# Two of a trunk kernel's products issued in halves of 256 tokens, each half with its own weight load

### What is the reference?

```python
def reference(x, ...):
    for l in range(DEPTH):                      # DEPTH = 2
        x = x + 0.5 * swiglu(rms_norm(x, norm_ffn1[l]), ffn1_w_gate[l], ffn1_w_up[l], ffn1_w_down[l])
        ...
        y_a = (jax.nn.gelu(yr) * hr) @ w_up_a[l]
        ...
        y_b = chunked_attention(qh, kh, vh, rel_table[l]) @ w_up_b[l]      # 1024 x 1024
        ...
        x = x + (gate_a * y_a + gate_b * y_b) @ w_out[l]                   # 1024 x 1024
        x = x + 0.5 * swiglu(rms_norm(x, norm_ffn2[l]), ffn2_w_gate[l], ffn2_w_up[l], ffn2_w_down[l])
    return x
```

### What does the change do?

The merge product's tiles 2 to 7 and all tiles of the output product keep their operands, banks and sums, but every matmul of 512 tokens becomes two of 256, each preceded by its own load of the same 128 x 128 weights. In the merge product (`by_halves`) the three matmuls of the first half come before the three of the second; in the output product (`by_weights`) the two halves follow each other for each of the three operand pairs.

```diff
+            def by_weights(b, w_hi, w_lo, x_hi, x_lo, start, stop):
+
+                for w, x_ in ((w_hi, x_lo), (w_hi, x_hi), (w_lo, x_hi)):
+                    for n in range(2):
+                        toks = slice(n * S // 2, (n + 1) * S // 2)
+                        ins = pe.matmul(ps[:, b, toks], w, x_[:, toks], start=start and w is w_hi and x_ is x_lo and not n,
+                                        stop=stop and w is w_lo and n == 1)
+                        if not begun[0]:
+                            ins.then_inc(chunk_begun, C.made(chunk_begun))
+                            begun[0] = True
+                return ins
+
+            def by_halves(b, w_hi, w_lo, x_hi, x_lo, start, stop):
+
+                for n in range(2):
+                    toks = slice(n * S // 2, (n + 1) * S // 2)
+                    ins = pe.matmul(ps[:, b, toks], w_hi, x_lo[:, toks], start=start and not n, stop=False)
+                    if not begun[0]:
+                        ins.then_inc(chunk_begun, C.made(chunk_begun))
+                        begun[0] = True
+                    pe.matmul(ps[:, b, toks], w_hi, x_hi[:, toks], start=False, stop=False)
+                    ins = pe.matmul(ps[:, b, toks], w_lo, x_hi[:, toks], start=False, stop=stop and n == 1)
+                return ins
+
...
-            def pair(groups, kt, banks, hi, lo, ready, wait, behind=None):
+            def pair(groups, kt, banks, hi, lo, ready, wait, behind=None, product=product):
...
                 for t in range(2, KD, 2):
-                    pair(G8, KD, (mix_bank(UB_T + t), mix_bank(UB_T + t + 1)), o_hi, o_lo, for_dve, False)
+                    pair(G8, KD, (mix_bank(UB_T + t), mix_bank(UB_T + t + 1)), o_hi, o_lo, for_dve, False,
+                         product=by_halves)
                 for t in range(0, KD, 2):
-                    pair(G8, KD, (mix_bank(OUT_T + t), mix_bank(OUT_T + t + 1)), m_hi, m_lo, for_dve, t == 0)
+                    pair(G8, KD, (mix_bank(OUT_T + t), mix_bank(OUT_T + t + 1)), m_hi, m_lo, for_dve, t == 0,
+                         product=by_weights)
```

### What does the profiler show before the change?

One profiled execution on the slowest core, in us unless ns is written; L12 is line 12 of the kernel. 1 busy time (PEld: TensorE's weight loads), 2 busy tenths in 40 slices (PEclk: granted clock), 3 DMA queues, 4 the chain that ended last, 5 costly groups with the idle time before them and its releaser, 6 DMA issues.

```text
span 2617.1 us, 31979 instructions
## 1 busy us (share of the span) xinstructions
PE 2602.7 (99%) x11804; PEld 2118.9 (81%) x11804; DVE 893.4 (34%) x1585; ACT 1117.8 (43%) x1635; POOL 1131.0 (43%) x478
## 2 busy tenths in 40 slices
PE   9999999999999999999999999999999999999999
PEld 7888887878877788888888888878888778888887
DVE  4223136751345332221132231458423453322210
ACT  5333235843546443332243332467445464433321
POOL 5444444455432344444444444444544324444443
PEclk9999999999999999999999999999999999999999
DMA  5333624423323223332333322243233222333322
GB/s 163 96 96 98 221 88 120 108 89 105 108 64 99 86 91 98 96 98 96 97 103 96 96 93 97 88 127 102 85 109 100 71 91 89 98 96 97 99 89 77
DMA packets 258614, 263.01 MB, mean 100 GB/s; under 512 B 9574, under 2 KB 243174, under 8 KB 258518
## 3 DMA queue, kind: packets, MB, share of 16 engines
q1 hardware_dynamic: 253178, 251.65, 31.2%
q10 hardware_dynamic: 5340, 10.02, 1.2%
HBM read 252.25 MB, written 10.57 MB: 100 GB/s over the span
## 4 chain that ended last, share of the span: by engine, by line
PE 95%; DVE 3%; ACT 1%; DMA 1%; issue 0%; SPq 0%; ACTq 0%; POOL 0%; DVEq 0%; POOLq 0%
PE ps L1382 29%; PE ps L1386 29%; PE ps L1387 29%; PE ps L1622 1%; PE ps L1680 1%; PE ps L1695 1%; PE ps L1640 1%; PE ps L1644 1%; PE ps L1645 1%; DVE scan L1195 1%; DVE scan L1187 1%; DVE u_parts L1160 0%; DVE scan L1192 0%; PE ps L1565 0%; PE ps L1569 0%; PE ps L1570 0%
## 5 line engine op out<-in xcount | busy, mean ns | idle before, releaser
L547 POOL TENSOR_TENSOR wlo<-raw,whi 128x1024 fp32r<-128x1024 f32 x466 | 1129.6, 2428 | 1464.7 <-ACT whi L571 1464.5
L1382 PE MATMUL ps<-h_lo,whi 128*128 128x512 f32 x2272 | 887.5, 391 | 4.8 <-DVE y L1127 4.6
L1387 PE MATMUL ps<-h_hi,wlo 128*128 128x512 f32 x2272 | 885.2, 390 | 0.0
L1386 PE MATMUL ps<-h_hi,whi 128*128 128x512 f32 x2272 | 885.1, 390 | 0.0
L571 ACT ACTIVATE whi<-raw 128x1024 fp32r<-128x1024 f32 x466 | 489.1, 1054 | 733.8 <-PE ps L1382 697.6
L1382 PEld LDWEIGHTS ps<-h_lo,whi 128*128 128x128 f32 x2272 | 427.2, 188 | 99.7 <-issue 10.6
L1387 PEld LDWEIGHTS ps<-h_hi,wlo 128*128 128x128 f32 x2272 | 427.0, 188 | 89.0
L1386 PEld LDWEIGHTS ps<-h_hi,whi 128*128 128x128 f32 x2272 | 427.2, 188 | 88.1
L1382 PE MATMUL ps<-act_lo,whi 128*128 128x512 f32 x704 | 274.0, 389 | 0.0
L1387 PE MATMUL ps<-act_hi,wlo 128*128 128x512 f32 x704 | 273.9, 389 | 0.0
L1386 PE MATMUL ps<-act_hi,whi 128*128 128x512 f32 x704 | 273.9, 389 | 0.0
(11 more groups left out here) (192 smaller groups left out, 2571.0 us busy)
## 6 DMA issues: line engine op xcount, KB each, us to landing
raw<-in_w_in SPq DMA_DIRECT2D x124, 512.0 KB
raw<-in_w_gate SPq DMA_DIRECT2D x88, 512.0 KB
raw<-in_w_up SPq DMA_DIRECT2D x88, 512.0 KB
raw<-in_w_down SPq DMA_DIRECT2D x80, 512.0 KB
rel_band<-rel_rows ACTq DMA_DIRECT2D x1, 8192.0 KB, 39.4
raw<-in_w_up_b SPq DMA_DIRECT2D x16, 512.0 KB
raw<-in_w_out SPq DMA_DIRECT2D x16, 512.0 KB
raw<-in_w_up_a SPq DMA_DIRECT2D x16, 384.0 KB
```

Of the source, the lines that this page charges most:

```text
L547: nc.gpsimd.tensor_tensor(wlo[:, s, :], raw[:, s, :], whi[:, s, :].bitcast(F32), ALU.subtract).then_inc(lo_made, 1)
L1382: ins = pe.matmul(ps[:, b, :], w_hi, x_lo, start=start, stop=False)
L1386: pe.matmul(ps[:, b, :], w_hi, x_hi, start=False, stop=False)
L1387: return pe.matmul(ps[:, b, :], w_lo, x_hi, start=False, stop=stop)
```

### How long did it take before?

| what | value |
|---|---|
| time, median of 3 runs | 2617.96 us (2617.94 to 2618.97) |
| span of the profiled execution | 2617.1 us |
| PE (matmul) busy | 2602.7 us, 99%, 11804 matmuls |
| PEld (weight load) busy | 2118.9 us, 81%, 11804 loads |
| ACT, POOL, DVE busy | 1117.8, 1131.0, 893.4 us |
| TensorE's granted clock | 9 (90% or more) in all 40 slices |
| share of the chain that ended last | PE 95%, DVE 3%, ACT 1%, DMA 1% |

### What happened to the run time?

Change in run time: +0.33%.

The changed kernel takes 2627.80 us (2626.90 to 2628.21, five runs) against 2618.73 us for the kernel before (five runs beside it): 9.1 us more, a ratio of 1.0033 with a 95% interval of 1.0020 to 1.0047. It is slower, by a third of a per cent.

A forecast was written before the change was run, and what follows sets the result against it. TensorE was taken to bound the kernel; 672 matmuls split into halves at 0.122 us each, 672 x (0.244 - 0.227), add 11 to 12 us, giving 2630 us, 2618.5 to 2655 in 8 of 10 cases.

The forecast's parts named there:

- That TensorE bounds the products and every added step reaches the end: Both products: no idle time before matmuls, chain of waits 95% PE, so any change of a matmul's step reaches the end.
- The count: Merge product's tiles 2 to 7 and output product, both layers: 288 + 384 = 672 matmuls of 512 become 1344 of 256.
- The step of a half: Both products: 0.122 us, 0.11 for the load and about 0.012 for the switch; 11 to 12 us more.
- The strongest rival: Both products: loads wholly hidden, 0.1135 us a half, time stays at 2618; within 0.2% was given 21%.
- The worse case: Both products: a load's full 0.188 us sets the step, 100 us more, 2718; no chance of its own given.
- The reading that two loads 0.11 us apart: Beginning of the merge product: a load occupies about 0.11 us; the rest of its recorded 0.19 is overlapping latency.

### Why was the prediction right?

**The main cause.** The kernel became 9.1 us slower, 2618.73 to 2627.80 us, because each matmul of these products, with the weight load that it brings, costs TensorE about 0.0133 us beside the tokens that it streams, and the change makes 672 more of them on an engine that never has time to spare there. A matmul of 512 tokens has a step of 0.2267 us from start to start, one of 256 a step of 0.1200. The difference is 0.1067 us for 256 tokens, so 0.0133 us is left that doesn't depend on tokens, and 672 x 0.0133 = 9.0 us. With the merge product alone in halves, 288 matmuls more, the kernel lost 3.4 us (interval 1.0 to 6.3; 3.8 by this count).

**That TensorE bounds the products and every added step reaches the end** was right. Neither product has idle time before its matmuls, before or after, and the two products together take 91.6 us in place of 87.2 in each layer, 8.9 us more in all; the span is 9.1 us longer.

**The count**, 672 matmuls of 512 tokens becoming 1344 of 256, was right: the page has 12476 matmuls after, 11804 before.

**The step of a half** was forecast as 0.122 us, which made 11 to 12 us more, 2630 us; it measured 0.120, which makes 9.0. The number was close, and what it was made of was wrong. It was taken as a load of 0.11 us and a switch of 0.012 on top, as if the load were the limit. With the products cut in quarters of 128 tokens, where the load is the limit, the step is 0.1116 us, switch included. So a half could go at 0.1116 if only loads counted, and goes at 0.120 because its own stream and the fixed cost take that long: 0.1067 + 0.0133. The switch has to be added to the stream, which it had been already at 512 tokens, and not to the load. Its size, 0.012, was nearly right; that the wrong sum came so near is luck of the size, since the stream of a half (0.1067) and a load (0.1116) happen to be almost equally long. For quarters the same sum, 0.122 for each piece, gives 672 x (4 x 0.122 - 0.2267), about 176 us, where 146.7 were lost.

**The strongest rival** was that loads are wholly hidden, so that a half costs half of 0.2267 and the time stays at 2618 us. It makes the same error from its other end. The loads are in fact hidden behind halves (0.1116 against 0.120), and the time rises all the same. Half of 0.2267 was the wrong price for a half, because the fixed part isn't halved.

**The worse case**, in which the recorded 0.188 us of a load sets the step and the kernel takes 2718 us, is excluded. Loads recorded as 0.19 us long begin every 0.120 us after the change and every 0.11 us with quarters. The reading that two loads 0.11 us apart at the beginning of the merge product show the load's real pace was right to 0.002 us.

**How near the edge the change stands.** With the same number of matmuls and loads, but cut as 384 and 128 tokens, the kernel loses 40.0 us in place of 9.1. The next load hides behind a 384 (step 0.1755 us) but not behind a 128, whose step is about 0.112 and not the 0.067 that stream and fixed cost would take. In quarters it loses 146.7 us. The page on TensorE of the Trainium skill ("TensorE: Matmul & The Clock Gate", section "LDWEIGHTS (loading the stationary operand)") gives a load as its columns divided by 1.2, in ns, which makes an estimate of 107 ns for 128 columns. The traces agree within 5 ns: load follows load after 111.6.

The same page of the Trainium skill, section "Back-to-back issue gap", gives a matmul of N columns taken by itself N/2.4 + 2.5 ns, a fixed part of 2.5 ns. It says there too that in a stream of loads and matmuls both set the spacing. By the formula alone the change would cost 672 x 2.5 ns, an estimate of 1.7 us; in these streams the measurement has 13.3 ns and 9.1 us, and decides.

**What stays open.** Every matmul here brings a load of its own, so the 0.0133 us isn't divided between the matmul, the exchange of weights and what a load may cost the matmul that it runs beside; two halves that share one load weren't tried. And the step of 384 tokens, 0.1755 us, is 0.002 above the straight line through 256 and 512 (0.1733), which no run here explains.

### What carries over to other kernels?

Where TensorE is busy without a gap, price a matmul with a load of its own as the larger of two things: a fixed cost plus its stream (here 0.0133 us plus 0.1067 us per 256 tokens), and the pace of the loads (here 0.1116 us for 128 x 128 float32 weights). Splitting a matmul costs one fixed part per added piece as long as each piece, with its fixed part, takes longer than a load (here 9.1 us for 672 added matmuls, 0.0135 each), and several times that once pieces are shorter (146.7 us for 2016 added matmuls, 0.073 each, in quarters of 128 tokens). Read the load's pace from the start of one load to the next where two follow each other, not from its recorded length (0.19 us here).

### What did the runs show of the hardware that was not expected?

The record of a matmul can begin before its weights are there. In the kernel cut as 384 and 128 tokens a matmul of 128 whose weights were waiting is 0.222 us long as a mean, and one that had to wait for them about 0.275, though both stream the same 128 tokens; the wait for the load appears as length of the matmul, not as idle time, and the waits listed for TensorE's matmuls show nothing of the 40 us lost (8.8 us in all there, 11.3 us in the kernel before).
